# Two-layer decoder trunk with a mixture of experts: branch order swapped, sort in two parts

### What does this kernel compute?

```python
# D = 1024, T = 256 tokens, 32 experts in 4 groups, inner size 256, all float32
g_sel = jnp.argmax(t @ w_group + b_group, axis=-1)            # one group per token
top_v, top_i = lax.top_k(e_in, 2)                             # two experts of it
combine = jnp.sum(one_hot(expert_id) * (p_group * softmax(top_v))[..., None], axis=1)
for e in range(32):
    hid = silu(t @ w_gate[e]) * (t @ w_up[e])
    y = y + combine[:, e:e + 1] * (hid @ w_down[e])
x = x + gate2 * y
```

### What does the change do?

Four things are edited. (1) On TensorE, ScalarE and VectorE the general path becomes the first arm of the branch and the straight path the `Else`; the flag gets its own signal and is computed earlier, ahead of the slot numbers. (2) The sort moves into both arms and is cut into two halves of 256 slots; in the straight path the second half and the turning of the spread weights stand among the first two experts. (3) `hn_rounded` and `hn_rest` are laid out so that a stationary factor of the sort is contiguous. (4) One-hots are made half by half, and the weights are computed after the first gathers.

```diff
-        hn_rounded = ... "p (t d) -> p t d", t=TC
+        hn_rounded = ... "p (t c q) -> p t c q", t=TC, c=DC
 # TensorE
+                def sort(half):
+                    slots = slice(half * T, (half + 1) * T)
+                    pe.wait_ge(*s.hn_rest_ready.at(4))
+                    pe.wait_ge(*s.onehot_ready.at(TC * (half + 1)))
+                    if half == 1:
+                        pe.wait_ge(*s.sorted_kept.at(4))
+                    for c in range(DC):
+                        for part in (hn_rounded, hn_rest):
+                            for t in range(TC):
+                                last = mm(ps[:, 4 + c // 2, (c % 2) * T:(c % 2 + 1) * T], part[:, t, c, :],
+                                          sorter[:, t, slots], ...)
+                        if c % 2:
+                            last.then_inc(s.sorted_done.sem, 1)
+                def turn_spread():
+                    pe.wait_ge(*s.weighted_ready.at(TC))
+                    pe.wait_ge(*s.sorted_kept.at(8))
+                    ...
-                pe.wait_ge(*s.sorted_kept.at(DC))
-                pe.wait_ge(*s.offs_ready.at(1))
+                pe.wait_ge(*s.flag_ready.at(1))
                 big = pe.value_load(flag[0:1, l:l + 1], min_val=0, max_val=1)
-                with pe.If(big == 0):
+                with pe.If(big == 1):
+                    sort(0)
+                    sort(1)
+                    turn_spread()
...
+                with pe.Else():
+                    sort(0)
+                    for e in range(NE):
+                        ...
+                        gate_up(slot_of(e), e % 2).then_inc(s.gate_up_used.sem, 1)
+                        if e >= 2:
+                            ...
+                            turn_y().then_inc(s.y_turned.sem, 1)
+                            ...
+                            down(slot_of(e - 1)).then_inc(s.expert_used.sem, 1)
+                        if e == 1:
+                            turn_spread()
+                        pe.wait_ge(*s.gate_up_kept.at(e + 1))
+                        turn_gate_up().then_inc(s.gate_up_turned.sem, 1)
+                        if e == 0:
+                            sort(1)
+                            ...
+                            down(slot_of(0)).then_inc(s.expert_used.sem, 1)
 # ScalarE
-                    nc.scalar.copy(hn_rounded[:, g // 2, part], ps[:, g, :]).then_inc(s.hn_kept.sem, 1)
+                    nc.scalar.copy(hn_rounded[:, g // 2, :, part],
+                                   ps[:, g, :].rearrange("p (q c) -> p c q", c=DC)).then_inc(s.hn_kept.sem, 1)
 # VectorE
+                rests((0, 1))
                 dve.wait_ge(*s.rank_done.at(1))
                 counts = ps[:, 5, 2 * NE:3 * NE]
                 do(v.tensor_copy(count_sb, counts))
+                mark(red(best[0:1, 0:1], count_sb[0:1, :], AX.X, ALU.max))
                 do(v.tensor_tensor_scan(start, ones[:, 0:NE], count_sb, 0.0, ALU.mult, ALU.add))
+                ts(flag[0:1, l:l + 1], best[0:1, 0:1], float(BLK), None, ALU.is_gt).then_inc(s.flag_ready.sem, 1)
+                rests((2, 3))
...
+                with dve.Else():
+                    dve.wait_ge(*s.sorted_kept.at(4))
+                    for e in range(2):
+                        gather(e, e)
+                    onehots(1)
+                    weights()
+                    weigh(0)
+                    step(0, 0)
+                    weigh(1)
+                    step(1, 1)
+                    keep_spread()
+                    for e in range(2, NE):
+                        step(e, e % 2, ahead=e < NE - 2)
```

More of the change, by code:

```diff
@@ L264, in trunk_kernel @@
         hn_rounded = same_memory("hn_rounded", arena_at + 4 * EX["made"][0], TC * D).rearrange(
-            "p (t d) -> p t d", t=TC)
-        hn_rest = same_memory("hn_rest", arena_at + 4 * (EX["made"][0] + TC * D), TC * D).rearrange("p (t d) -> p t d", t=TC)
+            "p (t c q) -> p t c q", t=TC, c=DC)
+        hn_rest = same_memory("hn_rest", arena_at + 4 * (EX["made"][0] + TC * D), TC * D).rearrange("p (t c q) -> p t c q", t=TC, c=DC)
         sorter = same_memory("sorter", arena_at + 4 * EX["onehot"][0], TC * PAIRS).rearrange(
@@ L353, in trunk_kernel @@
             merged_ready=4, out_done=2, pad_zero=1, logits_done=1, group_shifted=1, group_exp=1, gap_ready=1,
-            gap_exp=1, member_ready=1, rank_done=1, hn_turned=4, hn_kept=4, hn_rest_ready=4, onehot_ready=TC, offs_ready=1,
-            sorted_done=DC, sorted_kept=DC, weighted_ready=TC, spread_turned=1, spread_kept=1, tail_zero=1,
+            gap_exp=1, member_ready=1, rank_done=1, hn_turned=4, hn_kept=4, hn_rest_ready=4, onehot_ready=2 * TC, offs_ready=1,
+            sorted_done=DC, sorted_kept=DC, flag_ready=1, weighted_ready=TC, spread_turned=1, spread_kept=1, tail_zero=1,
             gate_up_used=NE, expert_used=NE, made_turned=8, made_kept=8, made_rest_kept=8, final_done=4)
@@ L753, in _ @@
                 keep_warm(8)
[L755 to L760, removed]
-                        for t in range(TC):
[L762 to L770, removed]
+                def sort(half):
[8 more added lines that the diff above has]
+                                last = mm(ps[:, 4 + c // 2, (c % 2) * T:(c % 2 + 1) * T], part[:, t, c, :],
+                                          sorter[:, t, slots], start=part is hn_rounded and t == 0,
+                                          stop=part is hn_rest and t == TC - 1)
+                        if c % 2:
[3 more added lines that the diff above has]
+                    pe.wait_ge(*s.sorted_kept.at(8))
+                    for j in range(4):
+                        for t in range(TC):
+                            last = turn(ps[:, 6 + j // 2, (j % 2) * T + t * P:(j % 2) * T + (t + 1) * P],
+                                        weighted[:, t, j * P:(j + 1) * P])
+                    last.then_inc(s.spread_turned.sem, 1)
                 def gate_up(slot, buffer):
@@ L800, in turn_y @@
                     return last
-                pe.wait_ge(*s.sorted_kept.at(DC))
-                pe.wait_ge(*s.offs_ready.at(1))
+                pe.wait_ge(*s.flag_ready.at(1))
                 big = pe.value_load(flag[0:1, l:l + 1], min_val=0, max_val=1)
-                with pe.If(big == 0):
[L806 to L831, removed]
+                with pe.If(big == 1):
+                    sort(0)
+                    sort(1)
+                    turn_spread()
+                    pe.wait_ge(*s.offs_ready.at(1))
                     for e in range(NE):
@@ L852, in _ @@
                     pe.wait_ge(*s.y_stored.at(NE * NBLK + 1))
+                with pe.Else():
+                    sort(0)
+                    for e in range(NE):
+                        pe.wait_ge(gate_up_in[l][slot_of(e)], 32 * (e // NEXP + 1))
+                        pe.wait_ge(*s.xe_ready.at(e + 1))
+                        gate_up(slot_of(e), e % 2).then_inc(s.gate_up_used.sem, 1)
+                        if e >= 2:
+                            pe.wait_ge(*s.y_kept.at(e - 1))
+                            if e >= 3:
+                                pe.wait_ge(*s.y_stored.at(e - 2))
+                            turn_y().then_inc(s.y_turned.sem, 1)
+                            pe.wait_ge(down_in[l][slot_of(e - 1)], 16 * ((e - 1) // NEXP + 1))
+                            pe.wait_ge(*s.hid_ready.at(e))
+                            down(slot_of(e - 1)).then_inc(s.expert_used.sem, 1)
[5 more added lines that the diff above has]
+                            sort(1)
+                            pe.wait_ge(down_in[l][slot_of(0)], 16)
+                            pe.wait_ge(*s.hid_ready.at(1))
+                            down(slot_of(0)).then_inc(s.expert_used.sem, 1)
+                    pe.wait_ge(*s.y_kept.at(NE - 1))
+                    pe.wait_ge(*s.y_stored.at(NE - 2))
+                    turn_y().then_inc(s.y_turned.sem, 1)
+                    pe.wait_ge(down_in[l][slot_of(NE - 1)], 16 * ((NE - 1) // NEXP + 1))
+                    pe.wait_ge(*s.hid_ready.at(NE))
+                    down(slot_of(NE - 1)).then_inc(s.expert_used.sem, 1)
+                    pe.wait_ge(*s.y_kept.at(NE))
+                    pe.wait_ge(*s.y_stored.at(NE - 1))
+                    turn_y().then_inc(s.y_turned.sem, 1)
+                    pe.wait_ge(*s.y_stored.at(NE))
                 pe.wait_ge(*s.spread_kept.at(1))
@@ L1027, in _ @@
                     act.wait_ge(*s.hn_turned.at(g + 1))
-                    part = slice((g % 2) * 512, (g % 2 + 1) * 512)
-                    nc.scalar.copy(hn_rounded[:, g // 2, part], ps[:, g, :]).then_inc(s.hn_kept.sem, 1)
+                    part = slice((g % 2) * 64, (g % 2 + 1) * 64)
+                    nc.scalar.copy(hn_rounded[:, g // 2, :, part],
+                                   ps[:, g, :].rearrange("p (q c) -> p c q", c=DC)).then_inc(s.hn_kept.sem, 1)
                 act.wait_ge(*s.group_shifted.at(1))
@@ L1035, in _ @@
```

(116 more changed lines are left out.)

### What did one profiled run look like?

How to read it: one execution, slowest core, us unless ns; L and a number is a source line. 1 busy time by engine, 2 the same in 40 slices (tenths; PEclk the granted TensorE clock), 3 DMA queues, 4 the chain that set the end, 5 groups by cost and what they waited for, 6 DMA issues and landing times.

```text
span 1024.4 us, 14670 instructions
## 1 busy us (share of the span) xinstructions
PE 920.6 (90%) x6008; PEld 638.0 (62%) x6008; DVE 494.1 (48%) x1073; ACT 223.1 (22%) x427; POOL 9.7 (1%) x20
## 2 busy tenths in 40 slices
PE   4799999998899999888689999999979999988886
PEld 3658888877755554444384787887866555544446
DVE  2678799798631111111048779989173111111113
ACT  2002331301412222112131223221032222211123
POOL 1000100000000000000000001000000000000000
PEclk9699999999799999999879998999989999999998
DMA  9999622679679999999954944343854999999951
GB/s 275 387 386 386 206 83 83 241 262 411 277 296 414 416 414 415 416 417 415 393 209 152 340 175 138 106 164 129 337 232 179 415 417 417 414 417 416 415 236 43
DMA packets 85832, 305.92 MB, mean 299 GB/s; under 512 B 4240, under 2 KB 6912, under 8 KB 69376
## 3 DMA queue, kind: packets, MB, share of 16 engines
q1 hardware_dynamic: 85344, 304.44, 76.0%
q0 software_dynamic: 416, 0.46, 0.6%
HBM read 303.84 MB, written 1.05 MB: 298 GB/s over the span
## 4 chain that ended last, share of the span: by engine, by line
PE 63%; SPq 12%; DVE 10%; DMA 9%; ACT 3%; issue 3%; DVEq 0%; ACTq 0%
PE ps L536 17%; PE ps L777 15%; PE ps L792 7%; DMA space<-in_w_up 7%; PE ps L530 5%; PE ps L480 5%; SPq L449 4%; DVE space L1162 4%; SPq L451 4%; SPq L455 3%; PE ps L691 3%; PE ps L717 2%; DMA space<-in_w_ada 2%; PE ps L762 2%; PE ps L471 2%
## 5 line engine op out<-in xcount | busy, mean ns | idle before, releaser
L777 PE MATMUL ps<-space,hT 128*64 128x256 f32 x2048 | 236.8, 384 | 28.5 <-DMA space<-in_w_up 26.0
L777 PEld LDWEIGHTS ps<-space,hT 128*64 128x64 f32 x2048 | 143.1, 137 | 105.6 <-DMA space<-in_w_up 31.7
L536 PE MATMUL ps<-hT,space 128*128 128x256 f32 x768 | 170.5, 383 | 0.0
L536 PEld LDWEIGHTS ps<-hT,space 128*128 128x128 f32 x768 | 146.5, 192 | 23.3 <-issue 3.3
L480 PEld LDWEIGHTS ps<-const,space 128*128 128x128 f32 (+1 forms) x564 | 67.0, 152 | 110.8 <-issue 99.7
L480 PE MATMUL ps<-const,space 128*128 128x128 f32 (+1 forms) x564 | 100.8, 306 | 31.6 <-issue 15.3
L1513 DVE COPY space<-ps 128x256 f32<-128x256 f32 x64 | 27.2, 425 | 209.7 <-PE ps L777 209.7
L792 PE MATMUL ps<-space,rstd 128*64 128x512 f32 x512 | 123.9, 604 | 0.0
L1048 ACT COPY space<-ps 128x512 f32 x64 | 37.8, 590 | 299.4 <-PE ps L480 299.4
L1162 DVE SCALAR_TENSOR_TENSOR space<-space,silu_c 128x512 f32<-128x512 f32 x132 | 99.2, 752 | 4.7
L1306 DVE SCALAR_TENSOR_TENSOR space<-space,taps 128x256 f32<-128x256 f32 x232 | 92.3, 476 | 0.0
(11 more groups left out here) (176 smaller groups left out, 752.9 us busy)
## 6 DMA issues: line engine op xcount, KB each, us to landing
space<-in_w_gate SPq DMA_DIRECT2D x64, 1024.0 KB, 19.5
space<-in_w_up SPq DMA_DIRECT2D x64, 1024.0 KB, 21.5
space<-in_w_down SPq DMA_DIRECT2D x64, 1024.0 KB, 19.1
space<-in_w_ada SPq DMA_DIRECT2D x24, 2048.0 KB, 15.0
space<-in_w_in SPq DMA_DIRECT2D x14, 2048.0 KB, 18.3
space<-in_w_out SPq DMA_DIRECT2D x4, 2048.0 KB, 8.2
space<-in_w_attn_out SPq DMA_DIRECT2D x2, 2048.0 KB, 8.3
space<-in_w_conv_out SPq DMA_DIRECT2D x2, 2048.0 KB, 8.7
```

Source lines behind the costliest of these rows:

```text
L536: last = mm(ps[:, bank + n // 2, (n % 2) * T:(n % 2 + 1) * T], wt[:, c, n * P:(n + 1) * P], hT[:, c, :], start=c == 0, stop=c == DC - 1)
L777: last = mm(ps[g * BLK:(g + 1) * BLK, 0, 0:FE], xe[:, buffer, c, :], gate_up_of(slot)[:, g, c, :], start=c == 0, stop=c == DC - 1)
```

### What were the times without the change?

| what | before |
|---|---|
| median of 3 runs | 1026.45 us (1025.32 to 1027.62) |
| profiled execution, and its span | 1026.23 us, 1024.4 us |
| TensorE matmul busy | 920.6 us (90%) |
| VectorE busy | 494.1 us (48%) |
| ScalarE busy | 223.1 us (22%) |
| HBM read | 303.84 MB, 298 GB/s over the span |

### What did the forecast say?

Two limits in turn: the sort until the first refill, then the weight stream (about 7.6 us per expert, TensorE 6.4). Block ends -10.0 us, later stream end +3.6 for both layers: -6.4, so 1020 us, range 1012 to 1028.

### What happened to the run time?

Faster: a run takes 0.92% less time than it did.

The changed kernel takes 1017.11 us (median of 4 runs, 1015.38 to 1019.37), against 1026.81 us for the kernel before in the same measurement (4 runs). The ratio is 0.9908, 95% interval 0.9883 to 0.9934: 9.7 us less. The profiled execution took 1018.34 us, its span is 1016.5 us.

A forecast was written before the change was run, and what follows sets the result against it.

The forecast's parts named there:

- The main cause: End of each expert block: TensorE's 6.27 and 3.87 us waits are the jump over the other branch; 6.0 and 3.5 off.
- The jump in front: Jump now before the sort, flag ready early, keep-warm matmuls meanwhile: sort starts about 1.5 us later in each layer.
- The forecast's way to a slower kernel: Block-end wait is no jump and stays, front jump costs full price; only 3.6 us remain, 1030 us; slower 0.12.
- What follows the stop: Behind the wait at the expert blocks' ends: 0.5 us taken off.
- The sort: Before the first refill: half the slots take about 5.5 us, not 9.6; 4 us less, 0.7 less behind it.
- The idle stream: After the first refill: second half stands ahead of first down matmul, refill loads wait longer; 5 us idle per layer.
- The layout: In the half sort: 0.11 us per 256-column matmul, first half on the low clock, about 5.5 us.
- the block ends: Ends of both expert blocks: 6.0 and 3.5 us off, 0.5 for what follows, 10.0 in all.

### Why was the prediction right, and where its sizes were off?

The forecast was 1020 us, 6.4 us less; measured were 1017.1, 9.7 us less.

- **The main cause, right.** The gain comes from the ends of the two expert blocks, where the jump over the general path stood bare: 13.8 us less, of which 9.6 are the stops behind the last store (6.27 and 3.87 us before, 0.28 after). The forecast read these stops as that jump, and took off 9.5. With the arms of the branch alone put back the stops returned (6.30 and 3.35 us), and the time rose from 0.9908 to 0.9948 of the kernel before: 9.1 us of stops, less 3.9 us as no jump then stood ahead of the sort, and smaller differences in the sort and the stream. One packet of instructions, and nothing else, arrives in the stop of the second layer; none arrives there in the changed kernel. The Trainium skill, "Runtime: NRT & Kernel Launch", section "Instruction fetch mechanics", states that a taken branch to a target outside the fetched window needs a DMA fetch before execution goes on; this trace agrees, with stops of 3.4 to 6.3 us. The longer ones stand where weights stream at 386 GB/s, the shorter ones where nothing else moves.
- **The jump in front, right in kind.** The forecast let it cost 1.5 us a layer because the flag is early. The sort started 2.6 us later in the first layer, where the weight stream still ran and the sort came 7.1 us after the flag. In the second it started 0.3 us sooner, though by the trace the jump still ended last there: the sort came 4.6 us after the flag and 0.68 us after its one-hots. That the early flag pays was shown by delaying only the flag in the changed kernel (0.9957); that the jump needs cover at all, by exchanging the arms alone, with the branch still behind the sort (0.9985). The forecast's way to a slower kernel, the stops staying while the jump in front costs its full price, was put at 1030 us, but that sum holds the jump at 1.5 us a layer; at the 6.27 and 3.87 us of the old stops I estimate 1037 us.
- **What follows the stop, mis-sized.** The forecast took 0.5 us for it, and 4.3 was gained: the turning of the results in the first layer fell from 9.5 to 5.5 us. The old trace has a second stop of 2.62 us inside it, and one packet of instructions arrives in that stop as well, so it reads as a second fetch behind the jump. It did not return when the arms were put back, though a jump stood there again; what decides whether this fetch shows stays open.
- **The sort, mis-sized.** The forecast took 4.7 us off each layer between the sort's start and the first refill. It was 3.8 and 2.5 us. In the first layer the half sort took 5.95 us where 5.5 were counted, and what stands behind it fell by 0.2 us and not by 0.7. In the second the first gate and up ran at a granted clock of 0.69 and took 5.36 us in place of 3.67; why is not shown, as the first layer's, after the same idle, ran at the full clock.
- **The idle stream, right.** The forecast counted 5 us of dry weight stream per layer because the second half of the sort holds back the first expert's down matmul and the second expert. Refill to last store grew by 4.7 and 4.0 us. With the whole sort put ahead of the first expert it shrank again, and the time was the same within the noise (0.9898 beside 0.9908). The halving saves nothing that can be seen: in the first layer it moves 4 us from before the refill to the dry stream behind it, in the second less.
- **The layout.** The forecast priced 256-column matmuls at 0.11 us from contiguous factors, and that held (0.12). It did not say how much hangs on it: with the factors read at a stride of eight floats again a load takes 337 ns in place of 192 and is no longer hidden, the matmuls stand 0.24 us apart, and the time went back to 1.0002 of the kernel before. The Trainium skill, "Advanced Engine Details and Errata", section "SBUF Cachelines", states that accesses which each touch another 16-byte line are penalised; a stride of eight floats does that, and the trace agrees.

In sum, over both layers: the block ends gave 13.8 us where 10.0 were counted and the halved sort 6.3 where 9.4 were; the later start of the sort cost 2.3 us where 3.0 were counted and the dry stream 8.7 where 10.0 were. The misses at the ends (3.8) and in the sort (3.1) go opposite ways, so it is in part luck that 1020 us came so near.

### What carries over to other kernels?

Where a run-time branch has a common arm and a large rare one, put the rare one first, so that the common arm falls through at its end, and have the flag ready well before the branch's first work, so that the jump runs beside other work: here some 5 us with little traffic, and some 7 us where weights still streamed. The exchange alone gave 0.9985 of the time before; the whole change gave 0.9957 with the flag late and 0.9908 with it early. When a matmul is halved in columns, its stationary loads double: look whether they were hidden only by the columns. Work moved behind the first refill of a full weight ring is not free if the next refill waits for it.

### What did the runs show of the hardware that was not expected?

A stationary factor of 128 by 128 float32r values took 192 ns to load when contiguous and 337 ns at a stride of eight floats; behind 512 columns (0.245 us apart) this could not be seen, behind 256 columns it doubled the spacing from 0.12 to 0.24 us. The stop at a block's end took 3.35 and 3.87 us with no other traffic and 6.27 and 6.30 us with weights streaming at 386 GB/s. From the flag to the first matmul behind the jump were 4.6 to 5.1 us with little or no other traffic, and 7.1 us in a stretch with the stream on, of which TensorE was idle for the last 4.96.
